# First modulation and first norm merged into one stage with stationary weights, and the gate's modulation moved into the FFN

### What is the reference?

```python
mod_x = (jax.nn.silu(c) @ w_ada[l] + b_ada[l]).reshape(B, N_MOD, D_MODEL)...     # 9 vectors of 1024
mod_c = (jax.nn.silu(c_ctx) @ w_ada[l] + b_ada[l]).reshape(N_MOD, D_MODEL)
def modulated_norm(x, g, mod, i):
    return rmsnorm(x, g) * (1 + mod[i + 1]) + mod[i]
x = x + 0.5 * mod_x[2] * swiglu(modulated_norm(x, norm_ffn1[l], mod_x, 0), ffn1_wg[l], ffn1_wu[l], ffn1_wd[l])
```

### Which lines change?

`load_constants`, `modulation` and the first `norm` become one stage, `first_norm`. It computes only vectors 0 and 1 (M_EARLY = 2). x is loaded first, by blocks of tokens; then w_ada comes in 8 pieces of 1 MB (256 columns, two feature tiles), alternately of the scale and the shift, in three buffers. The 128x128 tiles of w_ada are now the stationary operand, and the two columns of silu(c), silu(c_ctx) stream past them, so the result lies on the partitions at once: 16 matmuls to a piece. All sums of squares come before them on PE. DVE scales x by gain and root in one instruction, ACT adds the shift and rounds (hi), DVE makes lo; the work goes by feature tile, not by token block, and for the context the first product is POOL's.

Vector 2 is computed in the FFN's first round by row products: 80 products in all where there were 64, of which 3, 3, 3, 3, 2, 2 lie in the first six units, one in each of the others and one more in four of them. `first_gates` finishes the gate after the sixth unit. Both rows of silu(c) are kept; the second lies in the memory of the scan's masks, so `scan_masks` moves to POOL in `attention`.

```diff
-M_EARLY, M_ROWS = 3, 5
+M_EARLY, M_ROWS = 2, 5
...
+def first_norm(nc, k, hi, lo, ahead):
+    HALF = BANK // 2
+    TILES = HALF // P
+    GROUPS = KT // TILES
+    N = 2 * GROUPS
+    RING = 3
+    NB = len(BLOCKS)
+    C0, CN = BLOCKS[-1][:2]
+    def piece(i):
+        group, shift = divmod(i, 2)
+        n, at = divmod((1 - shift) * D + group * HALF, BANK)
+        return k.d_w_ada[n][:, :, at:at + HALF]
...
         @block.sync
         def _(sp):
             sp.dma_start(k.par[:], k.d_par).then_inc(par_loaded, 16)
             sp.dma_start(k.core[:], k.d_core).then_inc(par_loaded, 16)
-            sp.wait_ge(par_loaded, 32)
+            for b, (t0, tn, v) in enumerate(BLOCKS):
+                sp.dma_start(k.x[:, :, t0:t0 + tn], k.d_x[:, :, t0:t0 + tn]).then_inc(x_loaded[b], 16)
+            for i in range(N):
+                if i >= RING:
+                    sp.wait_ge(mod_ps, i - RING + 1)
+                sp.dma_start(w[:, i % RING], piece(i)).then_inc(loaded[i % RING], 16)
+            ahead.load(sp)
...
+            pool.wait_ge(rstd_ready, NB)
+            for kt in range(KT):
+                pool.tensor_tensor(xc[:, kt], k.x[:, kt, C0:C0 + CN], rstd[:, C0:C0 + CN], ALU.mult).then_inc(xc_ready, 1)
+            for kt in range(KT):
+                pool.wait_ge(gain_ready, kt // TILES + 1)
+                pool.wait_ge(xc_ready, kt + 1)
+                if kt >= RING:
+                    pool.wait_ge(lo_ready, NB * (kt - RING + 1))
+                pool.tensor_scalar(scaled[:, kt % RING, C0:C0 + CN], xc[:, kt], gain_of(kt, NB - 1), None,
+                                   ALU.mult).then_inc(context_ready, 1)
...
+            act.wait_ge(par_loaded, 32)
+            act.activation(sc[:].rearrange("p t v -> p v t"), k.par[:, c0:c0 + 2 * KT].rearrange("p (v t) -> p v t", v=2),
+                           ACT.Silu).then_inc(silu_ready, 1)
+            for b, (t0, tn, v) in enumerate(BLOCKS):
+                act.wait_ge(x_loaded[b], 16)
+                for kt in range(KT):
+                    i = b * KT + kt
+                    if i >= 2:
+                        act.wait_ge(sq_used, i - 1)
+                    act.activation(sq[:, i % 2, 0:tn], k.x[:, kt, t0:t0 + tn], ACT.Square).then_inc(sq_ready, 1)
+            for b, (t0, tn, v) in enumerate(BLOCKS):
+                act.wait_ge(inv_ready, b + 1)
+                act.activation(rstd[:, t0:t0 + tn], inv[:, 0:tn], ACT.Sqrt).then_inc(rstd_ready, 1)
+            for kt in range(KT):
+                for b, (t0, tn, v) in enumerate(BLOCKS):
+                    if b < NB - 1:
+                        act.wait_ge(scaled_ready, (NB - 1) * kt + b + 1)
+                    else:
+                        act.wait_ge(context_ready, kt + 1)
+                    act.activation(hi[:, kt, t0:t0 + tn], scaled[:, kt % RING, t0:t0 + tn], ACT.Identity,
+                                   bias=shift_of(kt, b)).then_inc(hi_ready, 1)
...
+            pe.wait_ge(ones_ready, 1)
+            for b, (t0, tn, v) in enumerate(BLOCKS):
+                for kt in range(KT):
+                    pe.wait_ge(sq_ready, b * KT + kt + 1)
+                    mm = pe.matmul(ps[:, b, 0:tn], ones[:], sq[:, kt % 2, 0:tn], start=kt == 0, stop=kt == KT - 1)
+                    mm.then_inc(sq_used, 1)
             pe.wait_ge(silu_ready, 1)
             for i in range(N):
+                pe.wait_ge(loaded[i % RING], 16 * (i // RING + 1))
                 if i >= 2:
+                    pe.wait_ge(mod_step, i - 1)
+                for t in range(TILES):
+                    for kt in range(KT):
+                        mm = pe.matmul(ps[:, NB + i % 2, 2 * t:2 * t + 2], w[:, i % RING, kt, t * P:(t + 1) * P], sc[:, kt],
+                                       start=kt == 0, stop=kt == KT - 1)
+                mm.then_inc(mod_ps, 1)
...
+            for b, (t0, tn, v) in enumerate(BLOCKS):
+                dve.wait_ge(sq_used, (b + 1) * KT)
+                if b:
+                    dve.wait_ge(inv_ready, b)
+                dve.tensor_scalar(ms[:, 0:tn], ps[:, b, 0:tn], 1.0 / D, EPS, ALU.mult, ALU.add).then_inc(ms_ready, 1)
+                dve.wait_ge(ms_ready, b + 1)
+                if b:
+                    dve.wait_ge(rstd_ready, b)
+                dve.reciprocal(inv[:, 0:tn], ms[:, 0:tn]).then_inc(inv_ready, 1)
+            def modulate(group):
+                for shift in range(2):
+                    i = 2 * group + shift
+                    at = (1 - shift) * KT + group * TILES
+                    dve.wait_ge(mod_ps, i + 1)
+                    dve.tensor_tensor(k.mod[:, at:at + TILES], ps[:, NB + i % 2, 0:2 * TILES].rearrange("p (t v) -> p t v", v=2),
+                                      k.par[:, b0 + at:b0 + at + TILES].unsqueeze(2).to_broadcast([P, TILES, 2]),
+                                      ALU.add).then_inc(mod_step, 1)
+                at = group * TILES
+                dve.wait_ge(mod_step, 2 * group + 2)
+                dve.scalar_tensor_tensor(
+                    out=k.gain[:, 0, :, at:at + TILES], in0=k.mod[:, KT + at:KT + at + TILES].rearrange("p t v -> p v t"), scalar=1.0,
+                    in1=k.par[:, g0 + at:g0 + at + TILES].unsqueeze(1).to_broadcast([P, 2, TILES]), op0=ALU.add,
+                    op1=ALU.mult).then_inc(gain_ready, 1)
+                dve.wait_ge(gain_ready, group + 1)
+            def scale(kt):
+                if kt % TILES == 0:
+                    modulate(kt // TILES)
+                if kt >= RING:
+                    dve.wait_ge(lo_ready, NB * (kt - RING + 1))
+                for b, (t0, tn, v) in enumerate(BLOCKS[:-1]):
+                    dve.scalar_tensor_tensor(out=scaled[:, kt % RING, t0:t0 + tn], in0=k.x[:, kt, t0:t0 + tn], scalar=gain_of(kt, b),
+                                             in1=rstd[:, t0:t0 + tn], op0=ALU.mult, op1=ALU.mult).then_inc(scaled_ready, 1)
+            dve.wait_ge(rstd_ready, NB)
+            scale(0)
+            for kt in range(KT):
+                if kt + 1 < KT:
+                    scale(kt + 1)
+                for b, (t0, tn, v) in enumerate(BLOCKS):
+                    dve.wait_ge(hi_ready, NB * kt + b + 1)
+                    dve.scalar_tensor_tensor(out=lo[:, kt, t0:t0 + tn], in0=scaled[:, kt % RING, t0:t0 + tn], scalar=shift_of(kt, b),
+                                             in1=hi[:, kt, t0:t0 + tn].bitcast(F32), op0=ALU.add,
+                                             op1=ALU.subtract).then_inc(lo_ready, 1)
...
-    BOTH = (M_ROWS - M_EARLY) * KT
-    ROW_UNITS = rounds * units - (NMOD - M_EARLY) * KT - BOTH
+    AT_ONCE = [3, 3, 3, 3, 2, 2]
+    SHARED, ALL = (M_ROWS - M_EARLY) * KT, (NMOD - M_EARLY) * KT
+    products = [(t, v) for v in (1, 0) for t in range(KT)]
+    products += [(t, 1) for t in range(KT, SHARED)] + [(t, 0) for t in range(KT, ALL)]
+    counts = AT_ONCE + [1] * (rounds * units - len(AT_ONCE))
+    for u in range(len(products) - sum(counts)):
+        counts[len(AT_ONCE) + u] += 1
+    unit_of = [u for u, n in enumerate(counts) for _ in range(n)]
...
+        c_rows = [ph.sb("c_row", [P, D])[:], k.masks[:]]
...
+            def load_piece(n):
+                if RAW <= n < rounds * PIECES:
                     sp.wait_ge(lo_done, n - RAW + 1)
                     sp.dma_start(raw[:, n % RAW], d_w[n]).then_inc(loaded[n % RAW], 16)
+            def load_ada(m):
+                if m < len(products):
+                    if m >= 2:
+                        sp.wait_ge(ada_step, m - 1)
+                    sp.dma_start(ada[m % 2], d_ada[products[m][0]]).then_inc(ada_loaded[m % 2], 16)
+            for v in (1, 0):
+                sp.dma_start(c_rows[v], k.d_c_rows[v]).then_inc(c_loaded, 16)
+            for m in range(2):
+                load_ada(m)
+            for n in range(2):
+                load_piece(n + RAW)
+            for u in range(rounds * units):
+                for n in split_in(u):
+                    load_piece(n + RAW)
+                for m, at in enumerate(unit_of):
+                    if at == u:
+                        load_ada(m + 2)
...
+            act.wait_ge(c_loaded, 32)
+            for row in c_rows:
+                act.activation(row, row, ACT.Silu).then_inc(c_ready, 1)
...
+            def first_gates():
+                at = M_EARLY * KT
+                late.wait()
+                dve.tensor_tensor(k.mod[:, at:at + KT], k.mod[:, at:at + KT],
+                                  k.par[:, b0 + at:b0 + at + KT].unsqueeze(2).to_broadcast([P, KT, 2]), ALU.add).then_inc(gate_step, 1)
+                dve.wait_ge(gate_step, 1)
+                dve.tensor_scalar(k.gate[:].rearrange("p v t -> p t v"), k.mod[:, at:at + KT], 0.5, None,
+                                  ALU.mult).then_inc(gate_step, 1)
+                dve.wait_ge(gate_step, 2)
...
+                    for m, at in enumerate(unit_of):
+                        if at == units * g + u:
+                            modulate(m)
+                if g == 0:
```

(58 more changed lines are left out.)

122 lines of the change are left out of this document (19 added, 103 removed).

### What does the profiler show before the change?

How to read it: one execution, slowest core, us unless ns; L and a number is a source line. 1 busy time by engine, 2 the same in 40 slices (tenths; PEclk the granted TensorE clock), 3 DMA queues, 4 the chain that set the end, 5 groups by cost and what they waited for, 6 DMA issues and landing times. The chain is left out here.

```text
span 2428.5 us, 27373 instructions; the slowest of 8 cores (2412.2 to 2428.5 us)
## 1 busy us (share of the span) xinstructions
PE 2065.2 (85%) x11317; PEld 1718.6 (71%) x11317; DVE 1132.9 (47%) x1789; ACT 690.0 (28%) x1080; POOL 236.7 (10%) x188
## 2 busy tenths in 40 slices
PE   6579999999999999985898798723999999984786
PEld 2258888888888888853775787612888888873565
DVE  0444434443453444355102366397445554544675
ACT  0431111111112111133214211542443444423464
POOL 3310000000000000012000000043223222101000
PEclk9779999999999999986998899666999999997799
DMA  7231321231122213101102301100000000008783
GB/s 230 86 96 52 105 70 61 70 105 63 59 87 81 76 52 105 52 27 44 61 12 84 104 32 60 65 0 0 1 1 1 1 1 5 1 1 272 275 292 113
DMA packets 40282, 176.40 MB, mean 73 GB/s; under 512 B 6080, under 2 KB 8928, under 8 KB 32608
## 3 DMA queue, kind: packets, MB, share of 16 engines
q1 hardware_dynamic: 40160, 174.66, 21.5%
HBM read 169.10 MB, written 5.54 MB: 72 GB/s over the span
## 5 line engine op out<-in xcount | busy, mean ns | idle before, releaser
L165 PE MATMUL ffn_ps<-h_lo,ffn_w_hi 128*128 128x512 f32 (+1 forms) x1056 | 374.9, 355 | 14.2 <-DVE ffn_w_lo L537 14.2
L166 PE MATMUL ffn_ps<-h_hi,ffn_w_lo 128*128 128x512 f32 (+1 forms) x1056 | 374.7, 355 | 0.0
L167 PE MATMUL ffn_ps<-h_hi,ffn_w_hi 128*128 128x512 f32 (+1 forms) x1056 | 374.4, 355 | 0.0
L165 PEld LDWEIGHTS ffn_ps<-h_lo,ffn_w_hi 128*128 128x128 f32 x1056 | 200.4, 190 | 42.9 <-DVE ffn_w_lo L537 14.9
L1464 ACT CAST sc_inverse<-sc_ps 128x512 fp32r<-128x512 f32 (+1 forms) x364 | 178.0, 568 | 151.2 <-PE sc_ps L1363 151.2
L166 PEld LDWEIGHTS ffn_ps<-h_hi,ffn_w_lo 128*128 128x128 f32 x1056 | 200.4, 190 | 27.6
L167 PEld LDWEIGHTS ffn_ps<-h_hi,ffn_w_hi 128*128 128x128 f32 x1056 | 200.2, 190 | 27.9
L594 DVE SCALAR_TENSOR_TENSOR first<-ffn_ps,gate,first 128x512 f32<-128x512 f32 (+1 forms) x264 | 170.6, 661 | 92.5 <-PE ffn_ps L167 92.5
L581 DVE TENSOR_TENSOR ffn_a_whole<-ffn_a_whole,ffn_ps 128x512 f32<-128x512 f32 (+1 forms) x66 | 39.5, 599 | 371.2 <-PE ffn_ps L167 371.2
L165 PE MATMUL ffn_ps<-ffn_a_lo,ffn_w_hi 128*128 128x512 f32 (+1 forms) x528 | 188.0, 356 | 5.8 <-DVE first L594 5.8
L166 PE MATMUL ffn_ps<-ffn_a_hi,ffn_w_lo 128*128 128x512 f32 (+1 forms) x528 | 187.1, 354 | 0.0
(11 more groups left out here) (383 smaller groups left out, 4210.3 us busy)
## 6 DMA issues: line engine op xcount, KB each, us to landing
ffn_raw<-in_w_ffn_dram SPq DMA_DIRECT2D x66, 512.0 KB, 4.6
first<-in_w_gu_dram SPq DMA_DIRECT2D x17, 1024.0 KB, 6.4
ffn_ada_w<-in_w_ada_late_dram SPq DMA_DIRECT2D x32, 512.0 KB, 3.6
row<-in_w_ada_late_dram SPq DMA_DIRECT2D x32, 512.0 KB, 3.7
ada_ada_w<-in_w_ada_dram SPq DMA_DIRECT2D x6, 2048.0 KB, 10.5
projection_raw<-in_w_rw_dram SPq DMA_DIRECT2D x15, 512.0 KB, 4.7
first<-in_w_gate_dram SPq DMA_DIRECT2D x6, 1024.0 KB, 18.4
first<-in_w_down_dram SPq DMA_DIRECT2D x6, 1024.0 KB, 5.6
```

The lines of the kernel that those rows point to most:

```text
L165: pe.matmul(out, whi, alo, start=start, stop=False)
L166: pe.matmul(out, wlo, ahi, start=False, stop=False)
L167: return pe.matmul(out, whi, ahi, start=False, stop=stop)
```

### What were the times without the change?

| | |
|---|---|
| runs, median of 3 (lowest, highest) | 2429.7 us (2428.8, 2430.5) |
| profiled execution, slowest of 8 cores (span from its first to its last instruction) | 2428.5 us |
| the other cores' spans | 2412.2 to 2427.4 us |
| PE busy in that span | 2065.2 us (85%) |
| DVE, ACT, POOL busy | 47%, 28%, 10% |
| first FFN matmul starts at | 140.9 us |
| bytes loaded before it | 12 MB of w_ada, 5 MB of x, 1 MB of FFN weights |

### Faster or slower?

The edit saved 1.2% of the run time.

The changed kernel takes 0.9876 of the time before (95% interval 0.9856 to 0.9897): 2430.5 us become 2400.5. That is 1.2% faster, as forecast in direction, and inside the range, but 10 us above the 2390 predicted. The other two took 2399.1 and 2402.0. The profiled span is 2400.2 (core 6, the slowest; 2384.4 to 2400.2 over the cores) against 2428.5.

What follows compares the result with a forecast made beforehand. The FFN is bound by PE, so the gain lies in the front ahead of its first matmul: -41.9 there and +2.4 in the FFN's first round make -39.5, giving 2390 us, range 2365 to 2404.

Steps and rivals of the forecast that it cites:

- Loads and sums: Start of the front: x's first block lands at 12.3 us, sums of squares run from 13.1 to 34.4.
- Roots: Front: DVE's reciprocals and the roots take about 8 us, to 42.5, hidden while PE works on two pieces; no cost.
- Pieces: Front: 256 two-column instructions at 0.215 us, double speed only in the first 2.1 us; 52.9 us, from 34.4 to 87.3.
- Tail: End of the front: DVE's remaining work after the last piece, 9.0 us, then 2.7 to the first FFN matmul at 99.0.
- Full clock: Front rival: the 256 piece instructions take 27 us, DVE becomes the bound, first FFN matmul 75.7, 2367 us; chance 0.15.
- Low clock on the sums: Front rival: sums of blocks 1 and 2 run at half speed, 9.2 us later, 2399 us; chance 0.12.
- no overlap: Front rival: two-column matmuls adding into the same columns must wait; doubled to 0.43 each, 2445 us; chance 0.03.
- The FFN's first round: FFN: 16 row products instead of 6 cost 2.4 us, 1.7 of it at the end of unit 5; loads fit.
- the high end: FFN's first round: with a landing of 5.9 us, two products take 7.1 and the round ends 6.3 us later still.
- the tenth wait: FFN, round 2: its last unit now has a product, giving PE one more wait of 0.6 to 0.7 us.
- c_rows and masks: Rows of silu(c) in the FFN and masks on POOL in attention: 0 us; high end 1.5 for the masks.
- After the FFN: Stages behind the FFN: they hang on its start, so what is saved ahead of it is saved in the span.

Runs made afterwards that it cites:

- e10_four_best: Changed kernel with 64-column matmuls, five PSUM banks and four w_ada buffers in the front, plus the first round of e5_shared_early; 2372.6 us, ratio 0.9761.
- e7_two_slots: Changed kernel with five PSUM banks for the pieces instead of two, still two columns; 2400.8 us, ratio 0.9883 to the kernel before.
- e5_shared_early: Changed kernel, first FFN round: each w_ada tile loaded once for both products, last four products in unit 4, none in unit 5; 2392.6 us, ratio 0.9848.
- e2_shared_load: Changed kernel, first FFN round: each w_ada tile loaded once for both vectors' products; 2400.2 us, ratio 0.986 to the kernel before.
- e3_gate_in_front: Changed front that also makes the gate's columns (four more pieces), with the FFN of the kernel before; 2411.6 us, ratio 0.9909.

### Why was the prediction right in its front and short in its sum?

- *Loads and sums.* Predicted 13.1 to 34.4, measured 14.49 to 36.5. The sums took 22.0 us instead of 21.3, and began 1.4 us later.
- *Roots.* No cost, as predicted: PE has no gap between pieces.
- *Pieces.* Predicted 52.9 us from 34.4 to 87.3, measured 51.46 us from 36.36 to 87.8 (51.1 to 52.3 over the cores). At 0.215 each they would be 55.0, so the part at full clock gave back 3.6 us instead of 2.1. The rate at low clock was that of the earlier trace rows. The page "TensorE: Matmul & The Clock Gate" of the Trainium skill (section "What's actually happening") has activity release the clock. Busy time in the profile was not enough for that here: PE was busy 51.52 of 51.60 us at a mean clock of 0.53, and only wider matmuls (e10_four_best: PE busy, clock 1.00) kept what had been released.
- *Tail.* Predicted 9.0 and 2.7, measured 11.4 together: first FFN matmul 99.27 against 99.0. Term of the front: -41.9 predicted, -41.6 measured (140.9 to 99.3 on the slowest cores). That it fits so closely is in part luck: the sums ended 2 us late, and the pieces were 1.4 us shorter.
- *Rivals on the front.* Full clock was not to be had with two columns (e7_two_slots); e10_four_best shows what it would have been worth (78.7 to 80.2; the rival said 75.7, with DVE as the bound, which it is). Low clock on the sums and no overlap are both excluded by 22.03 us and 0.20. The measured time lies where the rival of a low clock on the sums had put it (2399), but it came there by another way.
- *The FFN's first round: the step that failed.* It was put as 2.4 us, with 6.3 more as the high end. Measured on core 6: 930.7 - 920.1 = **10.6**, beyond that high end too. The loads of the tiles had no price of their own in those 2.4, since 34 us of them were to fit into 44. The path that the high end named, DVE late at the end of unit 5 through loads that two buffers hand out one by one, was right; the term that was mis-sized is the landing. I took 3.6 us from the earlier trace rows, the median over the whole FFN, which has about one such load to a unit. In the changed first round the same loads took 4.1 to 4.9 at the median on core 6, while the queue moved 185 GB/s from 99 to 165 us, and 7.0, 3.6, 5.7, 4.2, 5.2 and 3.6 us from issue to use for the six that DVE waited for. DVE waited 18.0 us for them, and PE 7.8 in one piece. What these six took above 3.6 is 7.7 us in all, nearly the whole of PE's stall. The eight cores say the same: where DVE waited 13.3 us for loads, PE stalled 3.1, at 18.0 us 7.8, and at 20.5 us 10.3, so the round had room for some 10 us of such waits and each further one went to PE whole. That the round's other loads are what made the landings longer is likely by the 185 GB/s, against 122 in the round before the change, but no run separates it.
- *What wasn't in the working at all:* the clock after the stall. 7.8 us without work put it at 0.50, and the matmuls behind it stepped at 0.427 instead of 0.227 us for 5.7 us: 5.7 x (1 - 0.227 / 0.427) = 2.7. So 7.8 - 0.6 of wait + 2.7 of clock + 0.6 for the tenth wait, which I had in, make 10.5 of the 10.6. e5_shared_early halves the loads and makes the last four products a unit earlier, and both parts go: 920.6 to 922.1. By e2_shared_load the shared loads alone cure the lateness; the earlier products alone weren't tried.
- *c_rows and masks.* 0 predicted; ACT has the rows ready at 107.6, when its first unit comes, and from attention's first matmul to its last it took 66.7 to 67.7 us before and 67.0 to 67.8 after. 0 measured, to 0.3 us.
- *After the FFN.* Predicted 0. From the last FFN matmul to the last matmul of all it took 1348.1 to 1357.5 us on the cores before, and 1349.6 to 1360.2 after; 2.8 more if the slowest core of each is compared. Part of the additional time is in the gap between attention and the next stage, in which PE waits for a first load: 10.5 to 11.9 us before, 11.1 to 14.7 after. It differs between cores and from run to run (up to 1364.4 in e3_gate_in_front). That the cores, now only 2 us apart at the FFN's start instead of 6, meet at the memory is a guess; no run here separates it, and it stays open.

Sum on the slowest cores: -41.6 + 10.6 + 2.8 = -28.2, and from 2428.5 to 2400.2 it is 28.3, the same but for rounding; the forecast was -39.5.

### What carries over to other kernels?

A landing time read in a stage was measured with that stage's loads: where a change puts ten more through the same two buffers, price it with a longer landing, and ask first whether the same bytes are loaded twice. A sum that shows that the loads fit (34 us into 44) leaves a margin of 10; work out what uses it up. A stall of several microseconds on PE costs its own length and then the clock's, here 7.8 and 2.7. When a stretch of small matmuls runs at half clock, look at its width and its gaps together: the first FFN matmul came no earlier by more PSUM banks alone, 4 us by wider matmuls alone, and 20 by both with the last gap closed.
